# Rotary halves exchanged on TensorE, far V kept on chip, and earlier releases in an encoder layer on eight cores

**Trace summary.** How to read it: one execution, slowest core, us unless ns; L and a number is a source line. 1 busy time by engine, 2 the same in 40 slices (tenths; PEclk the granted TensorE clock), 3 DMA queues, 4 the chain that set the end, 5 groups by cost and what they waited for, 6 DMA issues and landing times.

```text
span 3692.9 us, 57593 instructions; the slowest of 8 cores (3673.6 to 3692.9 us)
## 1 busy us (share of the span) xinstructions
PE 3201.0 (87%) x20364; PEld 1649.9 (45%) x20364; DVE 1844.9 (50%) x2073; ACT 1748.2 (47%) x2610; POOL 530.0 (14%) x319
## 2 busy tenths in 40 slices
PE   1767889998998999878998999899887899799998
PEld 1334475443443444447543444344445744344443
DVE  3424323566775542533466677553343355677732
ACT  3237175554443324728455454332653845454411
POOL 0100030001432010012000233101002100043310
PEclk9989999998999999989999999899998999899999
DMA  8873356122422554154422242356215441224132
GB/s 186 211 191 86 73 126 130 63 80 63 75 41 59 148 161 110 51 111 98 110 79 80 48 78 41 86 160 171 68 40 132 93 120 58 80 35 80 29 109 97
DMA packets 180996, 356.20 MB, mean 96 GB/s; under 512 B 110688, under 2 KB 123504, under 8 KB 174448
## 3 DMA queue, kind: packets, MB, share of 16 engines
q1 hardware_dynamic: 161568, 241.61, 22.2%
q0 software_dynamic: 18576, 109.78, 16.9%
q10 hardware_dynamic: 576, 1.12, 0.1%
HBM read 377.45 MB, written 76.40 MB: 123 GB/s over the span
## 4 chain that ended last, share of the span: by engine, by line
PE 70%; DMA 8%; DVE 7%; issue 5%; ACT 5%; SPq 3%; POOL 0%; DVEq 0%; ACTq 0%; POOLq 0%
PE ps L623 24%; PE ps L646 10%; PE ps L597 8%; PE ps L493 7%; PE ps L533 5%; PE ps L575 4%; PE ps L509 4%; PE ps L590 4%; PE ps L511 3%; ACT exp L735 2%; PE ps L480 2%; DMA w_down<-w_down 1%; DMA v_rows<-v_rows_b 1%; DVE sums L985 1%; DMA w_ada<-w_ada 1%
## 5 line engine op out<-in xcount | busy, mean ns | idle before, releaser
L623 PE MATMUL ps<-hT,w_up 128*128 128x512 bf16 x4224 | 918.2, 381 | 5.8 <-ACTq L402 4.9
L623 PEld LDWEIGHTS ps<-hT,w_up 128*128 128x128 bf16 x4224 | 414.2, 98 | 509.1 <-issue 15.7
L735 ACT ACTIVATE exp<-ps 128x448 bf16<-128x448 f32 (+7 forms) x864 | 416.2, 523 | 241.1 <-PE ps L511 213.1
L646 PE MATMUL ps<-w_down,gT 128*128 128x512 bf16 x1860 | 419.3, 387 | 32.8 <-DMA w_down<-w_down 32.8
L597 PE MATMUL ps<-hT,w_gate 128*128 128x512 bf16 x1536 | 353.6, 383 | 26.3 <-DVE sig L1071 17.8
L985 DVE COPY sums<-ps 128x512 f32<-128x512 f32 x192 | 119.2, 683 | 503.1 <-PE ps L533 503.1
L1147 POOL TENSOR_TENSOR gT<-t_gate,t_val 128x896 bf16<-128x896 f32 (+1 forms) x132 | 308.6, 2353 | 398.7 <-DVE t_gate L1105 366.5
L493 PE MATMUL ps<-hT,w_qk 128*128 128x512 bf16 x1536 | 337.4, 382 | 17.3 <-DVE v_rows_b L946 13.2
L646 PEld LDWEIGHTS ps<-w_down,gT 128*128 128x128 bf16 x1860 | 183.8, 100 | 255.2 <-issue 50.6
L779 ACT ACTIVATE squares<-ps 128x1024 bf16<-128x1024 f32 x96 | 98.2, 1023 | 417.6 <-PE ps L646 313.1
L829 ACT ACTIVATE t_gate<-ps,spt 128x1024 f32<-128x1024 f32 x132 | 158.8, 1204 | 249.7 <-POOL gT L1147 162.0
(11 more groups left out here) (179 smaller groups left out, 4473.9 us busy)
## 6 DMA issues: line engine op xcount, KB each, us to landing
w_up<-w_up POOLq DMA_DIRECT2D x66, 512.0 KB, 5.2
x_merge<-x SPq DMA_DIRECT2D x48, 512.0 KB, 4.3
x<-x_merge SPq DMA_DIRECT2D x48, 512.0 KB, 2.6
x<-x SPq DMA_DIRECT2D x48, 512.0 KB, 3.6
y<-x SPq DMA_DIRECT2D x48, 512.0 KB, 5.2
table<-tab SPq DMA_DIRECT2D x24, 741.0 KB, 4.7
x_next<-x SPq DMA_DIRECT2D x32, 512.0 KB, 4.6
w_qk<-w_qkv POOLq DMA_DIRECT2D x6, 2048.0 KB, 15.0
```

The source lines that it names most:

```text
L623: i = pe.matmul(bank(4 * half + tcn), lhsT=wup[u % 3][:, half * 1024 + k * 128:half * 1024 + k * 128 + 128], rhs=hT[:, k * S + tcn * 512:k ...
L646: i = pe.matmul(bank(2 * (q % 3) + hf), lhsT=gT[:, k * S + q * 128:k * S + q * 128 + 128], rhs=w, start=(k == 0), stop=(k == 21))
L735: act.activation(out=expb[gi % NEXP][:, 0:col], in_=bank(b, 0, col), func=AF.Exp, scale=0.125).then_inc(s_free[b], 1)
```

**Old kernel.**

| what | value |
| --- | --- |
| time, median of 3 runs | 3704.74 us (3704.51 to 3708.92) |
| the profiled execution: its own time, span of its slowest core | 3694.45 us, 3692.9 us |
| spans of the 8 cores | 3673.6 to 3692.9 us |
| TensorE matmuls busy | 3201.0 us (87%) |
| VectorE, ScalarE, GpSimd busy | 1844.9, 1748.2, 530.0 us |
| mean granted TensorE clock | 0.962 of full speed |
| hardware queue of the 161568 small and large transfers | 241.61 MB |

**Task.**

```python
def _token_mixer(h, w_in, rpb, w_branch_a, w_branch_b, w_out):
    qa, ka, va, qb, kb, vb, ga, gb = split(h @ w_in)              # 8 heads of 64 for a and for b
    qa, ka = _partial_rope(qa, pos), _partial_rope(ka, pos)       # the first 16 channels of a head
    ya = _dilated_mixture_attention(qa, ka, va)                   # |j| <= 64 steps of 1, 4 and 16 tokens, one softmax over the three
    yb = _neighbourhood_attention(qb, kb, vb, rpb)                # 8 x 16 window on a 32 x 64 grid, learned bias
    return (sigmoid(ga) * (ya @ w_branch_a) + sigmoid(gb) * (yb @ w_branch_b)) @ w_out

def _partial_rope(x, pos):
    x1, x2 = x[..., :8], x[..., 8:16]
    return concat([x1 * cos - x2 * sin, x1 * sin + x2 * cos, x[..., 16:]])

def _conv_ffn(h, w_up, conv_w, conv_b, w_down):                   # d_ff 2816, up to 5632 columns
    val, gate = split(conv3(h @ w_up, conv_w) + conv_b)
    return (gelu(gate) * val) @ w_down

x = x + gt1 * rms_norm(_token_mixer(rms_norm(x) * (1 + sc1) + sh1))
x = x + gt2 * rms_norm(_conv_ffn(rms_norm(x) * (1 + sc2) + sh2))
```

**Modification.**

- Rotary part: K of all heads is projected first, then Q. The rows of the weights are permuted so that one DMA per head pair gathers K's 32 rotary channels; Q takes one DMA per head. The exchanged halves are made by one matmul of the gathered rows with a permutation matrix, and VectorE reads them from the bank. K is put back after V row 5, Q after V row 12.
- V of the dilated attention is copied by ScalarE instead of VectorE, straight into the tile that the far groups read; only near and mid V still go through DRAM, mid by quarters.
- The groups of the dilated attention run far, mid, near, far, mid, so that banks 0 and 1 fill and close in another order; each bank is emptied once its own last group is done, numerators and denominators into separate tiles, two heads side by side on 128 partitions. Logarithm, exponential and product then run once for two heads.
- Feed-forward: 16 instead of 14 of the 22 weight chunks of the down-projection are loaded ahead, the other six in two parts; the convolution's taps are cut into other pieces, which free TensorE's banks in other portions; the next sequence's normalisation is done one tile earlier towards the end, and the barrier between sequences is gone.

The diff, cut to its core (replaced function bodies of the kernel before are not repeated):

```diff
+RES = tuple(4 * (p % 4) + p // 4 for p in range(16))
...
-    return [units16[i:i + 4] for i in range(0, 16, 4)] + [units1[i:i + 2] for i in range(0, 16, 2)] + [units4[i:i + 2] for i in range(0, 16, 2)]
...
+    return far[0:2] + mid[0] + mid[1] + [near[i:i + 2] for i in range(0, 16, 2)] + far[2:3] + mid[2] + far[3:4] + mid[3]
...
+DONE = [[max(i for i, g in enumerate(groups) if any(piece[0] == b for unit in g for piece in unit[6])) + 1 for b in range(4)] for groups in GROUPS]
+FIRST = [min(i for i, g in enumerate(GROUPS[1]) if g[0][0] == order) for order in range(3)]
+RDEN_AT = ((4, 5, 6, 7), (1, 3, 5, 7))
...
-DN0 = 14
-HALVES = ((0, 896), (896, 2048))
+DN0 = 16
+NEXT_LN = [(q,) for q in range(10)] + [(10, 11)] + [(q + 1,) for q in range(11, 15)] + [()]
+HALVES = ((0, ((1536, 2), (1, 512))), (512, ((1, 1024),)))
...
+QK_ORDER = ([(hp, qk) for hp in range(4) for qk in range(2)], [(hp, qk) for qk in (1, 0) for hp in range(4)])
+ROT_Q = 8
...
-    v16 = [at("v_far%d" % i, 114688 + 6144 * i, [128, 16 * 192], BF16) for i in range(2)]
-    k1 = [at("k_near%d" % i, 126976 + 4096 * i, [128, S], BF16) for i in range(2)]
-    k4 = [at("k_mid0", 135168, [128, S], BF16), at("k_mid1", 196608, [128, S], BF16)]
-    vrow = [at("v_rows_b", 139264, [128, 3072], BF16), at("v_rows_a", 126976, [128, 3072], BF16)]
+    v16 = at("v_far", 114688, [128, 16 * 768], BF16)
+    k1 = at("k_near", 192512, [128, S], BF16)
+    k4 = [at("k_mid0", 188416, [128, S], BF16), at("k_mid1", 196608, [128, S], BF16)]
...
-    sums = [at("sums%d" % i, 163840 + 8192 * i, [128, S], F32) for i in range(2)]
-    rden = at("rden", 180224, [128, S], F32)
+    num = [at("num%d" % i, 163840 + 8192 * i, [128, S], F32) for i in range(2)]
+    den = [at("den", 180224, [128, S], F32), at("den_b", 57344, [128, S], F32)]
...
-    rb = [at("rot_swapped%d" % i, 167936 + 8192 * i, [128, S], BF16) for i in range(2)]
...
+            if mixer and r == ROT_Q:
+                pe_rot(pe, s, 0)
...
+    def pe_rot(pe, s, qk):
+        pe.wait_ge(s_ra[qk], (128, 64)[qk] * (s + 1))
+        for c in range(4):
+            b, g = F["rot", s, qk, c]
+            if g:
+                pe.wait_ge(s_free[b], g)
+            pe.matmul(bank(b), lhsT=swapb[:], rhs=ra[qk][:, c * 512:(c + 1) * 512], start=True, stop=True).then_inc(s_full[b], 1)
...
-        if mixer == 1 and e == 0 and i in (4, 12):
-            pe.wait_ge(s_kc, (s * 4 + hp) * 2 + i // 8 + 1)
+        if mixer == 1 and e == 0 and i in FIRST[1:]:
+            pe.wait_ge(s_kc, (s * 4 + hp) * 2 + 3 - FIRST.index(i))
...
-        if mixer == 1 and e == 0 and i in (0, 4, 12):
-            pe.wait_ge(s_va[(i + 4) // 8][hp % 2], (64 if i == 12 else 16) * (s * 2 + hp // 2 + 1))
+        if mixer == 1 and e == 0:
+            order, _, block = GROUPS[1][i][0][:3]
+            if i == FIRST[1]:
+                pe.wait_ge(s_va[hp % 2], 16 * (s * 2 + hp // 2 + 1))
+            elif order == 2 and block % 4 == 0:
+                pe.wait_ge(s_vm[hp % 2][block // 4], 16 * (s * 2 + hp // 2 + 1))
...
-            pe.wait_ge(s_rot, 256 * (s + 1))
+            pe.wait_ge(s_rotk, 64 * (s + 1))
+            pe.wait_ge(s_rotq, 128 * (s + 1))
+            for r in range(16):
+                pe.wait_ge(*freed(("v", s, 1, r)))
...
-        pe.wait_ge(s_right, 4 * (s * 22 + 22))
-        pe.wait_ge(s_wdn1, 16 * (s + 1))
+        pe.wait_ge(s_right, 6 * (s * 22 + 22))
+        pe.wait_ge(s_wdn1, 32 * (s + 1))
...
+    def act_v(act, s):
+        act.wait_ge(s_pad, 10 * s + 10)
+        for r in range(16):
+            b, _ = F["v", s, 1, r]
+            act.wait_ge(*full(("v", s, 1, r)))
+            act.activation(out=tap(v16, 12288, r * 768, [(192, 4), (128, 2), (1, 64)]), in_=bankap(b, 0, [(128, 4), (64, 2), (1, 64)]),
+                           func=AF.Identity).then_inc(s_free[b], 1)
...
-    def act_rden(act, s, mixer, h, k):
-        u, e = (s * 2 + mixer) * 8 + h, h % 2
-        lo, hi = (k % 2) * 1024, (k % 2) * 1024 + 1024
-        d = rden[64 * e:64 * e + 64, lo:hi]
+    def den_slot(s, mixer, hp):
+        return hp % 2 if s and mixer == 0 else 0
+    def act_rden(act, s, mixer, hp, k):
+        p = (s * 2 + mixer) * 4 + hp
+        half = den[den_slot(s, mixer, hp)][:, k % 2 * 1024:k % 2 * 1024 + 1024]
         if k < 2:
...
+            for e in range(2):
+                for b in (2 * k, 2 * k + 1) if mixer else range(4):
+                    act.wait_ge(*freed(("acc", s, mixer, 2 * hp + e, b)))
+            act.activation(out=half, in_=half, func=AF.Ln).then_inc(s_ln, 1)
         else:
-            act.wait_ge(s_ln, 2 * u + k - 1)
-            act.activation(out=d, in_=d, func=AF.Exp, scale=-1.0).then_inc(s_rden, 1)
+            act.wait_ge(s_ln, 2 * p + k - 1)
+            act.activation(out=half, in_=half, func=AF.Exp, scale=-1.0).then_inc(s_rden, 1)
...
-        extra = {(h + 1) * NG[mixer] + 6 + 2 * k: (h, k) for h in range(7) for k in range(4)}
+            if mixer:
+                act_v(act, s)
+        extra = {(2 * hp + 2) * NG[mixer] + RDEN_AT[mixer][k]: (hp, k) for hp in range(3) for k in range(4)}
...
-        if qk == 0:
+        if qk == 1:
             dve.wait_ge(s_cs, 16 * (s + 1))
...
+        dve.wait_ge(s_ra[qk], (128, 64)[qk] * (s + 1))
+        for c in range(4):
+            m = (s * 2 + 1 - qk) * 4 + c
+            lo, hi, p0 = c * 512, (c + 1) * 512, c % 2 * 512
+            b, _ = F["rot", s, qk, c]
+            if m >= 2:
+                dve.wait_ge(s_rp, m - 1)
+            dve.tensor_tensor(out=ropt[0][:, p0:p0 + 512], in0=ra[qk][:, lo:hi], in1=csb[:, lo:hi], op=ALU.mult).then_inc(s_rp1, 1)
+            dve.wait_ge(*full(("rot", s, qk, c)))
+            dve.tensor_tensor(out=ropt[1][:, p0:p0 + 512], in0=bank(b), in1=csb[:, S + lo:S + hi], op=ALU.mult).then_inc(s_free[b], 1)
+            dve.wait_ge(s_rp1, m + 1)
+            dve.wait_ge(*freed(("rot", s, qk, c)))
+            dve.tensor_tensor(out=ra[qk][:, lo:hi], in0=ropt[0][:, p0:p0 + 512], in1=ropt[1][:, p0:p0 + 512], op=ALU.add).then_inc(s_rp, 1)
+    def dve_copy(dve, s, mixer, h, b):
+        hp, e = h // 2, h % 2
+        p = (s * 2 + mixer) * 4 + hp
+        dve.wait_ge(s_pv, group_index(s, mixer, h * NG[mixer] + DONE[mixer][b]))
+        one = s == 0 or mixer == 1
+        if p >= 2 - one:
+            dve.wait_ge(s_att, p - 1 + one)
+        d, n_ = den[den_slot(s, mixer, hp)], num[hp % 2]
+        for t, p0 in ((d, 64 - 64 * e), (n_, 64 * e)):
+            if mixer == 0:
+                out, in_ = tap(t, S, b, [(128, 4), (512, 4), (4, 32)], 64 * e, 64), bankap(b, 0, [(128, 4), (32, 4), (1, 32)], p0, 64)
+            else:
+                out, in_ = t[64 * e:64 * e + 64, b * 512:(b + 1) * 512], bank(b, 0, 512, p0, 64)
+            i = dve.tensor_copy(out=out, in_=in_)
+        i.then_inc(s_free[b], 1)
+    def dve_att(dve, s, mixer, hp):
+        p = (s * 2 + mixer) * 4 + hp
+        dve.wait_ge(s_rden, 2 * (p + 1))
+        dve.tensor_tensor(out=att[mixer][:, hp * S:(hp + 1) * S], in0=num[hp % 2][:], in1=den[den_slot(s, mixer, hp)][:], op=ALU.mult).then_inc(s_att, 1)
...
+            for qk in (1, 0):
+                dve_rope(dve, s, qk)
             if s == 0:
                 dve_mod(dve, 10)
...
-            dve_copies(dve, s, mixer, h)
-            if h:
-                dve_att(dve, s, mixer, h - 1)
+            if h and h % 2 == 0:
+                dve_att(dve, s, mixer, h // 2 - 1)
+            for b in range(4):
+                dve_copy(dve, s, mixer, h, b)
...
-        pool.wait_ge(s_rot, 256 * (s + 1))
-        for i in range(4):
-            pool.wait_ge(s_vst[i], 16 * (8 * s + 8))
+        pool.memset(tap(v16, 12288, 64, [(192, 64), (1, 64)]), 1.0).then_inc(s_pad, 1)
+        pool.wait_ge(s_rotk, 64 * (s + 1))
+        pool.wait_ge(s_rp, 8 * (s + 1))
         for hp in range(4):
             if hp >= 2:
                 pool.wait_ge(s_pv, group_index(s, 1, (2 * hp - 2) * NG[1]))
-            pool.tensor_copy(out=k1[hp % 2][:], in_=tap(kt[hp], S, 0, [(1, 128), (128, 16)])).then_inc(s_kc, 1)
-            pool.tensor_copy(out=k4[hp % 2][:], in_=tap(kt[hp], S, 0, [(128, 4), (1, 128), (512, 4)])).then_inc(s_kc, 1)
-        pool.dma_start(out=wab[:], in_=wab_d.ap()).then_inc(s_wab, 16)
+            pool.tensor_copy(out=k4[hp % 2][:], in_=tap(kt[hp], S, 0, [(512, 4), (1, 128), (128, 4)])).then_inc(s_kc, 1)
+            if hp == 3:
+                pool.dma_start(out=wab[:], in_=wab_d.ap()).then_inc(s_wab, 16)
+            if hp >= 1:
+                pool.wait_ge(s_pv, group_index(s, 1, (2 * hp - 1) * NG[1] + FIRST[1] + 8))
+            pool.tensor_copy(out=k1[:], in_=tap(kt[hp], S, 0, [(1, 128), (128, 4), (512, 4)])).then_inc(s_kc, 1)
...
-        pool_times(pool, u)
-        pool.wait_ge(s_gT, 2 * (s * 22 + 22))
-        pool.dma_start(out=wdn1[:], in_=wdn_d.ap()[:, DN0 * D:22 * D]).then_inc(s_wdn1, 16)
+        for k0, k1_, done in ((DN0, DN0 + 4, 21), (DN0 + 4, 22, 22)):
+            if done == 22:
```

(101 more changed lines are left out.)

224 lines of the change are left out of this document (91 added, 133 removed).

**Estimate beforehand.** The prediction took TensorE to bound the kernel, 3201.0 of 3692.9 us busy. Terms 3 x (14 + 14 + 9) + 2 x 5 gave 121 us, cut to 110 for new waits: 3595 us, range 3545 to 3665.

**Outcome.** Run time went down by 3.2%.

The changed kernel takes 0.9681 (95% interval 0.9662 to 0.970) of the time of the kernel before, about 3586 us against 3704.6 us; three executions took 3584.06, 3586.43 and 3587.81 us.

What follows compares the result with a forecast made beforehand.

Steps and rivals of the forecast that it cites:

- The attentions: Both attentions: a third of 43.4 us TensorE idle, 14 us per sequence, from halved logarithms and exponentials and earlier-emptied banks.
- 683 ns or less: Bank copies in the attentions: they double in number, at 683 ns or less each, but start earlier.
- The slower side: At 48 head ends, emptying banks in two copies holds TensorE, 65 us; rotary stage gains nothing: about 3770 us, chance 0.06.
- The rotary part: Rotary stage: 14 of 20.1 us TensorE idle gained; some 6 remain, as mid K copy precedes the third group.
- The end of the feed-forward part and the turn: FFN end: 9 of 17.1 us idle gained per sequence; turn to next sequence: 5 of 6.4 us, twice.

**Why the time fell as forecast, and which terms were wrong.**

**Main cause.** ScalarE's work on the denominators stood in TensorE's way in both attentions of the kernel before, and the change halves it: logarithm and exponential now run once for two heads on 128 partitions, in 1054 ns, where one head on 64 partitions took 1051 ns. The windows of the two attentions in sequence 2, neighbourhood then dilated, before (two lines) and after (two lines); the fourth busy time is ScalarE's:

```profile
1445.00:1542.80 97.80, 72.19 (x576) 44.88 (x576) 41.40 (x34) 82.01 (x157) 0.42 (x1) 0.98 0.30 80
1639.10:1774.50 135.40, 110.82 (x1920) 98.40 (x1920) 35.05 (x38) 111.44 (x188) 37.66 (x16) 0.96 0.54 117
```

```profile
1403.30:1504.60 101.30, 78.72 (x576) 50.10 (x576) 69.45 (x62) 68.21 (x141) 0.00 (x0) 0.87 0.31 77
1595.40:1707.90 112.50, 106.28 (x1536) 96.55 (x1538) 48.28 (x64) 98.17 (x173) 21.84 (x11) 0.97 0.45 97
```

Before, ScalarE was busier than TensorE in the first (82.0 against 72.2 us) and as busy in the second (111.4 against 110.8), and TensorE's largest waits, apart from those for the rotary part, were for its exponentials, 17.0 and 11.8 us. With half the columns of the denominators' work left out in six of eight heads of the kernel before, and nothing else touched, it became 49 us faster (0.9868, interval 0.984 to 0.9896), its attentions 0.91 us shorter for each us that ScalarE lost. Giving the work back to the changed kernel, in two instructions of 64 partitions for each, made it 107 us slower and left 0.9976 (0.9961 to 0.9991) of the time before. The change takes 13.8 us from ScalarE in this neighbourhood and 13.3 us in this dilated attention, 80.7 us in all six, which at 0.91 is an estimate of 73 us, of the 110.4 us by which the profiled span fell. The Trainium skill, page "VectorE: DVE Perf Modes", in the section on the TRN2 errata, gives ScalarE's time as a fixed number of cycles plus the elements along the free dimension, with no term for the partitions. The two durations agree with that.

**The attentions (42 us forecast).** The forecast took a third of the idle time of the two together, because fewer logarithms and earlier releases would help; no row gave the third. The two together fell by 73.6 us, 53.9 without far V, whose wait the forecast counted with the rotary part. Nearly all of it came from the dilated one.

- The dilated attention fell by 70.8 us. By the estimate 36 are ScalarE's. Waits for far V were 19.7 us in the three sequences and are gone. Of the remaining 15, the product with mid V has its part: the new order of the tokens lets one matmul do what took four, and cutting it into four again cost 21.6 us (15.4 as the mean of the eight cores). The forecast went by idle time alone and did not see that part: TensorE's busy time in this attention fell too, from 110.8 to 106.3 us in sequence 2.
- The neighbourhood attention fell by 2.8 us, 11 as the mean of the eight cores. About the same 13.8 us of ScalarE's time per sequence were saved there, an estimate of 37 us, but its copies now write every fourth word to put tokens back in order, and take 1068 instead of 688 ns. With the copies left contiguous, the reordering left out, the three attentions were 34.0 us shorter, 36.8 less than in the kernel before. The forecast counted the copies at "683 ns or less"; that step failed. Before, the reordering cost VectorE more, 4017 ns in the product of each head, but the trace shows no engine waiting for it; in the copies it holds TensorE's accumulators. The page "Vector Engine (DVE) Microarchitecture Reference" of the Trainium skill, section 5.2, measures a destination that hops 4 KiB at every element at 1.71 against 1.05 ns per column. Here, with a step of four words, the difference is (1068 - 688) / 512 = 0.74 ns per column. In that row it is 0.66.

**The slower side (two copies per bank hold TensorE, 65 us, about 3770).** It is real and the release bank by bank is what prevents it: with the banks emptied after the whole head the kernel took 3748.9 to 3751.7 us, slower than before. So the early release pays for the doubled copies; no run shows how much it gains beyond that.

**The rotary part (14 us per sequence, 6 us to remain).** The size held: its idle time went from 20.1 to 5.6 us, and 6.8 of the fall are far V. The reason for the rest was wrong. The K copy on GpSimd took 3.73 us and was done before the first score. TensorE waits 5.4 us for the rotated Q, whose eight transfers are issued one after the other behind V row 12, here the last of them and the first score in the timelines of the issuing queue and of TensorE:

```profile
1590.96 0.59 SPq L1408 DMA_DIRECT2D q3o<-rot  x1
...
1595.38 0.27 PE L551 MATMUL ps<-q0e,k 128*128 128x128 bf16 x1 [5.41 <-issue]
```

From the first of the eight issues to the end of the last pass 5.6 us, to its landing another 1.8, and then 2.0 us that the profile gives to no releaser. That the issue of these eight is the limit was read from the timeline and not tried.

**The end of the feed-forward part and the turn (37 us forecast, 18.9 measured).** The wait for the last weights did go, as forecast: 12.8 us before, 1.5 after at the end of sequence 1. But the forecast named no other wait there. TensorE's waits at that end, before (two lines) and after (two lines):

```profile
PE ps L646 <- DMA w_down<-w_down: 12.8, 1, 12.8
PE ps L469 <- DVE h_rows L926: 9.1, 3, 4.4
```

```profile
PE ps L496 <- DVE h_rows L989: 22.5, 3, 10.9
PE ps L695 <- DMA w_down<-w_down: 1.5, 1, 1.5
```

The next sequence's normalisation has one buffer, loaded anew after each tile, 10 to 11 us a round at first (loads at 1141.3, 1152.4, 1163.7 and 1173.6 us), and it begins only when GpSimd's last product of the feed-forward part is done. TensorE comes earlier and waits for it instead: 11.3 us less for weights, 13.4 us more for normalised rows. The last sequence has no next one: there the down-projection fell by 14.0 us (177.6 to 163.6), against 3.1 and 1.8 in the other two. The mean of the eight cores is clearer still: 177.3 to 164.4 us in the last, and no gain in the others (189.5 and 189.0 before, 189.8 and 189.0 after), although the turn's own idle time, which fell from 6.4 to 0.1 us, is part of them.

**The sum.** 121 us were added up and 11 taken off for new waits; 110.4 us of span went. Rotary part with far V 36.7 of 42, attentions without it 53.9 of 42, end of the sequence 18.9 of 37. Errors of both signs cancelled, so that 3595 us came as near to the measured 3586 as it did is in part luck.

What stays open: how much of the dilated attention's last 15 us is the mid product and how much the release, since undoing one also lowers the clock (0.92, 0.90 and 0.95 instead of 0.97 in sequence 2), so that the parts undone one at a time (75 us of dilated attention for the release, 52 for ScalarE's work, 21.6 for the mid product) add up to far more than the gain of 70.8.

**What to carry to other kernels.**

Here a logarithm or a copy on 64 of 128 partitions cost what one on all 128 did (1051 and 1054 ns, 689 and 683 ns), so put two heads side by side before the work that follows, on the engine whose waits end last. When this doubles the copies out of the accumulators, release each accumulator as its own last contribution lands, and keep reordering strides out of these copies: a dearer instruction that no engine waits for can cost less. When a wait at the end of a stage is removed, look for the chain that ran hidden beside it; a sequence without that chain shows what the removal is worth alone.

**What was not expected of the hardware.**

Fewer and longer waits of TensorE, with about the same sum, went with a lower clock. In the neighbourhood attention of sequence 2 all its waits added up to about 27 us before and 24 us after, but before none was longer than 1.3 us and the granted clock averaged 0.98, and after they were up to 3.6 us and the clock averaged 0.87. The same 576 matmuls were busy 78.7 instead of 72.2 us. The largest group of these waits before (first line) and after (second line; line, releaser: us in total, times, longest):

```profile
PE ps L533 <- ACT exp L735: 17.0, 24, 1.3
PE ps L579 <- ACT exp L792: 11.4, 8, 3.2
```

The clock stood at 0.50 of full speed, the lower of the two levels, in the window of 6 us in which the longest wait, 3.6 us for a table of the bias, ended:

```profile
1424.00:1430.00 6.00, 5.00 (x23) 3.10 (x24) 2.14 (x3) 2.22 (x5) 0.00 (x0) 0.50 0.20 49
```

The eight cores agree: 0.98 to 1.00 before in this stage, 0.87 to 0.90 after. No run changed the length of the waits alone, so that it is the length that lowers the clock is not shown. The Trainium skill, page "TensorE: Matmul & The Clock Gate", Part 1, has the array run at 1.2 or 2.4 GHz by its recent activity. The rows fit that.
